# Zero matmuls ahead of the first projection, its first weight slabs split in three pieces, and a convolution moved ahead of a key norm

**Trace summary.** How to read it: one execution, slowest core, us unless ns; L and a number is a source line. 1 busy time by engine, 2 the same in 40 slices (tenths; PEclk the granted TensorE clock), 3 DMA queues, 4 the chain that set the end, 5 groups by cost and what they waited for, 6 DMA issues and landing times.

```text
span 560.8 us, 10461 instructions; the slowest of 8 cores (556.8 to 560.8 us)
## 1 busy us (share of the span) xinstructions
PE 546.4 (97%) x4277; PEld 515.3 (92%) x4277; DVE 240.8 (43%) x531; ACT 221.3 (39%) x381; POOL 87.6 (16%) x175
## 2 busy tenths in 40 slices
PE   3999999999899999999999999999999999999998
PEld 3999998998676767999999999999999999999998
DVE  3888654956457584134333310022713333432000
ACT  4955429588988572432212211033224212221000
POOL 0057123224130000211111101000011111111000
PEclk9999999999899999999999999999999999999999
DMA  8943002142756399999889889888688999888850
GB/s 200 321 153 114 5 35 75 50 152 82 266 224 223 124 280 314 301 325 337 275 283 293 268 274 296 275 270 275 200 250 269 305 319 299 279 279 275 284 173 17
DMA packets 38255, 126.70 MB, mean 226 GB/s; under 512 B 4672, under 2 KB 8256, under 8 KB 37696
## 3 DMA queue, kind: packets, MB, share of 16 engines
q1 hardware_dynamic: 37920, 121.85, 67.9%
q0 software_dynamic: 288, 4.19, 2.1%
HBM read 119.00 MB, written 7.02 MB: 225 GB/s over the span
## 4 chain that ended last, share of the span: by engine, by line
PE 88%; ACT 4%; DVE 3%; DMA 2%; issue 1%; SPq 1%; ACTq 0%; DVEq 0%
PE psum L801 59%; PE psum L611 12%; PE psum L650 6%; DMA x_window<-x 2%; PE psum L744 2%; PE psum L759 1%; PE psum L695 1%; PE psum L665 1%; PE psum L777 1%; PE psum L732 1%; DVE xc_then_h L1357 1%; DVE window_sums L1472 1%; ACT xn_window_split L997 1%; ACT window_squares L1000 1%; ACT lru_i L932 0%
## 5 line engine op out<-in xcount | busy, mean ns | idle before, releaser
L801 PE MATMUL psum<-xn_a,slab_whole 128*128 128x138 f32 (+1 forms) x1536 | 181.8, 281 | 0.0
L801 PEld LDWEIGHTS psum<-xn_a,slab_whole 128*128 128x128 f32 x1536 | 181.4, 190 | 0.0
L801 PE MATMUL psum<-hidden,slab_whole 128*128 128x138 f32 x768 | 90.6, 281 | 0.0
L801 PEld LDWEIGHTS psum<-hidden,slab_whole 128*128 128x128 f32 x768 | 90.4, 190 | 0.0
L611 PE MATMUL psum<-xn_window_split,slab_hi 128*128 128x344 f32 (+1 forms) x288 | 69.7, 322 | 0.0
L1136 ACT ACTIVATE gate_conv<-gate_padded,params 128x142 f32<-128x142 f32 x48 | 24.2, 505 | 95.6 <-DVE gate_padded L1621 95.6
L1608 DVE TENSOR_TENSOR x_residual<-x_residual,psum 128x138 f32<-128x138 f32 (+1 forms) x32 | 9.2, 299 | 106.0 <-PE psum L801 97.0
L1618 DVE TENSOR_TENSOR gate_padded<-psum,rms_scale_own 128x132 f32<-128x132 f32 (+1 forms) x48 | 14.2, 295 | 92.4 <-PE psum L801 87.2
L611 PEld LDWEIGHTS psum<-xn_window_split,slab_hi 128*128 128x128 f32 x288 | 50.3, 189 | 1.2 <-issue 1.1
L611 PE MATMUL psum<-xn_window_split,slab_lo 128*128 128x344 f32 (+1 forms) x144 | 46.3, 322 | 0.0
L1294 POOL TENSOR_TENSOR gate_scaled<-gate_conv,rms_scale_own 128x132 f32<-128x132 f32 x48 | 21.2, 441 | 151.6 <-ACT gate_conv L1142 151.6
(11 more groups left out here) (206 smaller groups left out, 688.7 us busy)
## 6 DMA issues: line engine op xcount, KB each, us to landing
slab_whole<-slabs SPq DMA_DIRECT2D x176, 512.0 KB, 5.6
slab_raw<-slabs SPq DMA_DIRECT2D x18, 512.0 KB, 5.0
x_window<-x SPq DMA_DIRECT2D x8, 517.0 KB, 11.8
k_pages_of_sequence<-slab_raw SPq DMA_DIRECT2D x1, 2048.0 KB, 7.1
v_pages_of_sequence<-slab_raw SPq DMA_DIRECT2D x1, 2048.0 KB, 7.7
k_pages<-k_pages_of_sequence SPq DMA_DIRECT2D x1, 2048.0 KB, 10.9
v_pages_then_tokens<-v_pages_of_sequence SPq DMA_DIRECT2D x1, 2048.0 KB, 12.6
out_cv<-v_tokens_odd SPq DMA_DIRECT2D x2, 512.0 KB, 6.9
```

What stands on the lines that cost most here:

```text
L801: mm = pe.matmul(out[:, first:T], w.whole_block(n + r, k), src[:, r * KT + k, first:T], start=start and r == 0 and i == 0, stop=stop and last)
```

**Old kernel.**

| what | value |
|---|---|
| median of 3 runs | 562.75 us |
| the profiled execution: its own time, its span | 562.6 us, 560.8 us |
| TensorE busy (share of the span) | 546.4 us (97%) |
| VectorE, ScalarE, GpSimd busy | 43%, 39%, 16% |
| share of TensorE in the chain that ended last | 88% |
| TensorE's idle times by releaser: high part of the first slab piece (from the start) | 8.7 us |
| the same: last convolution, `xc_then_h` L1357 | 2.4 us, once |
| the same: no releaser shown, L777 | 0.8 us, once |
| 24 gate matmuls (L665) of channel group 2, at 118.23 us | 1.98 us |
| granted TensorE clock from 146 to 160 us, mean | 0.88 |

**Computes.**

```python
def rglru(xc, h0, w_r, b_r, w_i, b_i, lam):
    ...
    r = jax.nn.sigmoid(jnp.einsum('bthc,hcd->bthd', xf, w_r.astype(jnp.float32)) + b_r)
    i = jax.nn.sigmoid(jnp.einsum('bthc,hcd->bthd', xf, w_i.astype(jnp.float32)) + b_i)
    log_a = -C_LRU * r * jax.nn.softplus(-lam.astype(jnp.float32))
    a = jnp.exp(log_a).reshape(b, t, W_B)
    u = (jnp.sqrt(-jnp.expm1(2.0 * log_a)) * (i * xf)).reshape(b, t, W_B)
    ...
    _, h = lax.associative_scan(_lin_combine, (a, u), axis=1)

def even_mixer(xn, h0, conv_buf, attend, w_in, gq, gk, sb_bias, w_conv, b_conv, w_r, b_r, w_i, b_i, lam, w_out):
    proj = xn @ w_in
    q, k, v, xb, gb = jnp.split(proj, [W_A, 2 * W_A, 3 * W_A, 3 * W_A + W_B], axis=-1)
    q = rmsnorm(q.reshape(b, t, H_A, HD_A), gq)
    k = rmsnorm(k.reshape(b, t, H_A, HD_A), gk)
    ...
    xc, new_buf = causal_dwconv(xb, conv_buf, w_conv, b_conv)
    h, h_last = rglru(xc, h0, w_r, b_r, w_i, b_i, lam)
    o_b = h * jax.nn.gelu(gb)
    out = jnp.concatenate([o_a, o_b], axis=-1) @ w_out
```

**Modification.** GpSimd clears the buffer `v_tail`, and TensorE multiplies it five times into a spare bank before `first_x`. The first two slabs come in two pieces of 256 columns and a rest of 512, instead of one piece and a rest of 768; x slices 2 and 3 are now loaded ahead of the rests. ScalarE makes the high part of one second piece and of both rests. The three column sums run together at the end of `first_x`. `conv(3)` moves ahead of the last two gate tiles and of `key_norm(2)`; the two small copies of each convolution's last rows go behind its taps; the low part of the last key squares moves from GpSimd to VectorE; `q_squares` moves behind `value_block(0)` on ScalarE.

```diff
-PIECE = 2 * P
+PIECE, PIECES = 2 * P, 2
...
             for k in range(KT):
                 sp.dma_start(x_raw[:, k, :], dram["x"][:, k, :]).then_inc(x_in[k], 16)
                 if k == 0:
-                    w.load_piece(sp, 0)
-                    w.load_piece(sp, 1)
-                elif k == 1:
+                    w.load_piece(sp, 0, 0)
+                    w.load_piece(sp, 1, 0)
+                if k == 1:
+                    w.load_piece(sp, 0, 1)
+                    w.load_piece(sp, 1, 1)
+                elif k == 3:
                     w.load(sp, 0)
                     w.load(sp, 1)
...
             def first_x():
+                pe.wait_ge(zeros_ready, 1)
+                for _ in range(5):
+                    pe.matmul(ps[:, 7, :], v_tail[:, 0:P], v_tail[:, :], start=True, stop=True)
                 for k in range(KT):
...
-                        if k == 0 and s == 0:
-                            pe.wait_ge(w.piece_hi, j + 1)
-                        elif k == 0 and s == 1:
-                            pe.wait_ge(w.piece_lo, j + 1)
-                        elif k == 2 and s == 0:
+                        if k in (0, 2) and s == 0:
+                            pe.wait_ge(w.piece_hi[j][k // 2], 1)
+                        elif k in (0, 2) and s == 1:
+                            pe.wait_ge(w.piece_lo[j][k // 2], 1)
+                        elif k == 4 and s == 0:
                             pe.wait_ge(w.hi_ready, j + 1)
-                        elif k == 2 and s == 1:
+                        elif k == 4 and s == 1:
                             w.ready(pe, j)
...
-                        if last and (j, s) == (1, 0):
-                            window_sums(0, 2)
...
-                window_sums(2, 3)
+                window_sums()
...
                 act.wait_ge(a_ready, j + 1)
+                act.wait_ge(pk_copied, 2 * j + 2)
                 act.activation(xb[:, j, 0:W], at[:, :], ACT.Square).then_inc(asq_ready, 1)
...
                 if k == 1:
+                    w.piece_hi_act(act, 1, 1)
+                elif k == 3:
                     w.split_hi(act, 1)
...
             head_scales("ks", 2)
-            q_squares()
             head_scales("ks", 3)
             act.wait_ge(rcol_ready, 1)
             value_block(0)
+            q_squares()
             value_block(1)
...
+            pool.memset(v_tail[:, :], 0.0).then_inc(zeros_ready, 1)
...
             gated_input(2)
-            k_squares_low(3)
...
                 o.after()
-                o.did(dve.tensor_copy(pk[:, j, 0, :], xb[:, j, LRU_PAD + SEQ - 3:LRU_PAD + SEQ]))
-                o.did(dve.tensor_copy(pk[:, j, 1, :], xb[:, j, XB - 3:XB]))
                 o.did(dve.tensor_scalar(xc[:, :], xb[:, j, 3:XB], column("w_conv", 12 + j), column("b_conv", j),
...
+                dve.tensor_copy(pk[:, j, 0, :], xb[:, j, LRU_PAD + SEQ - 3:LRU_PAD + SEQ]).then_inc(pk_copied, 1)
+                dve.tensor_copy(pk[:, j, 1, :], xb[:, j, XB - 3:XB]).then_inc(pk_copied, 1)
...
                                          ).then_inc(gain_ready, 1)
+                if j == 2:
+                    k_squares_low(3)
...
                 if k == 1:
-                    w.split_first_hi(dve)
-                    w.split_lo_dve(dve, 1)
+                    w.piece_hi_dve(dve, 0, 1)
+                    w.piece_lo_dve(dve, 0, 1)
+                    w.piece_lo_dve(dve, 1, 1)
                     continue
...
+                if k == 3:
+                    w.split_lo_dve(dve, 1)
-            minus_lambda()
...
+            minus_lambda()
...
             recur(2)
+            conv(3)
             own_columns(gate_own[:, 2, :], ("g", 2, 0))
             own_columns(gate_own[:, 3, :], ("g", 3, 0))
             key_norm(2)
-            conv(3)
             key_norm(3)
             recur(3)
             query_norm()
```

More of the change, by code:

```diff
@@ L148, in __init__ @@
             sem(n) for n in ("slab_hi_ready", "slab_lo_ready_dve", "slab_lo_ready_pool", "slab_of_tile_used"))
-        self.piece_in = [sem(f"first_piece{n}_in") for n in range(FIRST_SLABS)]
-        self.piece_hi, self.piece_lo = sem("first_piece_hi"), sem("first_piece_lo")
+        self.piece_in, self.piece_hi, self.piece_lo = (
+            [[sem(f"piece{at}_of_slab{n}_{what}") for at in range(PIECES)] for n in range(FIRST_SLABS)]
+            for what in ("in", "hi", "lo"))
         self.last_use = slab_uses()
-        self.next = dict(act=1, dve=0, pool=FIRST_SLABS)
+        self.next = dict(act=0, dve=0, pool=FIRST_SLABS)
     def load(self, sp, n):
@@ L156, in load, with piece, load_piece, piece_hi_dve @@
             self.wait_raw_free(sp, n - RING)
-        first = PIECE if n < FIRST_SLABS else 0
+        first = PIECES * PIECE if n < FIRST_SLABS else 0
         sp.dma_start(self.raw[:, n % RING, first:D], self.slabs[n][:, first:D]).then_inc(self.loaded[n % RING], 16)
[L160 to L169, removed]
+    def piece(self, part, n, at):
+        return part[:, n, at * PIECE:(at + 1) * PIECE]
+    def load_piece(self, eng, n, at):
+        eng.dma_start(self.piece(self.raw, n, at), self.slabs[n][:, at * PIECE:(at + 1) * PIECE]
+                      ).then_inc(self.piece_in[n][at], 16)
+    def piece_hi_dve(self, dve, n, at):
+        dve.wait_ge(self.piece_in[n][at], 16)
+        dve.tensor_copy(self.piece(self.hi, n, at), self.piece(self.raw, n, at)).then_inc(self.piece_hi[n][at], 1)
+    def piece_hi_act(self, act, n, at):
+        act.wait_ge(self.piece_in[n][at], 16)
+        act.activation(self.piece(self.hi, n, at), self.piece(self.raw, n, at), ACT.Copy).then_inc(self.piece_hi[n][at], 1)
+    def piece_lo_dve(self, dve, n, at):
+        dve.wait_ge(self.piece_hi[n][at], 1)
+        dve.tensor_tensor(self.piece(self.lo, n, at), self.piece(self.raw, n, at), self.piece(self.hi, n, at).bitcast(F32),
+                          ALU.subtract).then_inc(self.piece_lo[n][at], 1)
     def wait_lo(self, eng, n):
@@ L195, in load_whole @@
         sp.dma_start(self.whole[:, (i + RING) % WHOLE, :], self.slabs[n]).then_inc(self.whole_loaded[i % WHOLE], 16)
-    def split_first_hi(self, dve):
-        dve.wait_ge(self.loaded[0], 16)
-        dve.tensor_copy(self.hi[:, 0, PIECE:D], self.raw[:, 0, PIECE:D]).then_inc(self.hi_ready, 1)
     def split_hi(self, act, upto):
@@ L204, in split_hi @@
             act.wait_ge(self.loaded[r], 16 * (n // RING + 1))
-            if n == 1:
-                act.wait_ge(self.hi_ready, 1)
             if n >= RING:
                 self.wait_used(act, n - RING)
-            first = PIECE if n < FIRST_SLABS else 0
+            first = PIECES * PIECE if n < FIRST_SLABS else 0
             act.activation(self.hi[:, r, first:D], self.raw[:, r, first:D], ACT.Copy).then_inc(self.hi_ready, 1)
@@ L217, in _split_lo @@
             eng.wait_ge(self.hi_ready, n + 1)
-            part = slice(PIECE, D) if n < FIRST_SLABS else cols
+            part = slice(PIECES * PIECE, D) if n < FIRST_SLABS else cols
             eng.tensor_tensor(self.lo[:, r, part], self.raw[:, r, part], self.hi[:, r, part].bitcast(F32), ALU.subtract
@@ L467, in build @@
             "pk_ready", "vz_ready", "v_squares", "v_sums", "v_scale_ready", "vtok_ready", "ws_ready"))
-        u_ready, mixed_odd, stored = sem("u_ready"), sem("mixed_odd"), sem("stored")
+        pk_copied = sem("conv_rows_copied")
+        u_ready, mixed_odd, stored, zeros_ready = sem("u_ready"), sem("mixed_odd"), sem("stored"), sem("zeros_ready")
         block = ctx.enter_context(nc.Block())
@@ L524, in _ @@
             sp.dma_start(dram["out_h"], h_own[:, :, :]).then_inc(stored, 16)
+            sp.wait_ge(pk_copied, 8)
             sp.dma_start(dram["out_conv"], pk[:, :, :, :]).then_inc(stored, 16)
@@ L593, in first_x, with window_sums @@
                                 banks.fill(mm, ("x", j, c))
-                window_sums(2, 3)
-            def window_sums(first, end):
+                window_sums()
+            def window_sums():
                 pe.wait_ge(const_in, 16 * 4)
                 pe.wait_ge(sq_added, KT - 1)
-                for c, (a, b) in list(enumerate(CUT))[first:end]:
+                for c, (a, b) in enumerate(CUT):
                     banks.wait_free(pe, ("sum", c))
@@ L1362, in conv, with k_squares_low @@
                         step.then_inc(xc_ready, 1)
+                dve.tensor_copy(pk[:, j, 0, :], xb[:, j, LRU_PAD + SEQ - 3:LRU_PAD + SEQ]).then_inc(pk_copied, 1)
+                dve.tensor_copy(pk[:, j, 1, :], xb[:, j, XB - 3:XB]).then_inc(pk_copied, 1)
+            def k_squares_low(j):
+                dve.wait_ge(head_sq_hi, j + 1)
+                dve.wait_ge(head_sq_lo, j)
+                dve.tensor_tensor(kq[:, 1, :], nb[:, j % 2, :], kq[:, 0, :].bitcast(F32), ALU.subtract
+                                  ).then_inc(head_sq_lo, 1)
             def recur(j):
@@ L1450, in own_columns @@
                 banks.take(dve.tensor_tensor(dst, banks.out(key)[:, 0:T], rb0[:, OWN:WIN], ALU.mult), key)
```

(5 more changed lines are left out.)

**Predicted.** TensorE, busy for 97% of the span, was taken to bound the kernel, so only its idle or half-clock time could be won. 1.0 + 2.0 = 3.0 us off 562.75 gave 559.7 us, between 557.6 and 561.8.

**Effect.** The kernel now needs 0.62% less time.

The changed kernel takes 558.88 us (median of 6 runs), beside 562.51 us for the kernel before: a ratio of 0.9938 with a 95% interval from 0.9925 to 0.995, or 3.5 us less. The profiled execution took 559.5 us, its slowest core (core 3) spans 557.7 us; in the profile of before the slowest was core 5.

The account below looks back on a forecast made before the run.

Parts of the forecast that it names:

- The zeros save 2 us and half of it comes back, 1.0 us net: At the start, the raised clock saves about 2 us in the first slice; waits near slices 2 and 4 leave 1.0.
- The risk that the prediction put first: Strongest way to the other side: zeros overrun the first slice and the delayed scalar chain starves the logits, giving 563.5 us.
- The wait of 2.39 us shrinks by 1.6 us: TensorE's wait for the last convolution, which starts 1.6 us sooner when moved ahead of the gate tiles and key norm.
- The gates run in 3.29 us and will run in 1.98: The 24 gate matmuls behind the last convolution: most of their slow stretch goes, 1.3 us and some on the next tile.
- The chain on ScalarE starts no sooner and caps the second part at about 2 us: Query squares wait for the key norm; 2.8 us of slack before the logits and a 0.7 us delay limit the gain.
- the second part: Gain from moving the last convolution forward: over 3 us for TensorE, counted as 2.0 us.
- The cap: Limit of about 2 us on the last convolution's gain, from 2.8 us of slack between query norm and logits.
- From there TensorE is bound by its own work: From the logits on, TensorE's own work sets the time; no gain or loss was sized there.
- The sum of 3.0 us: Whole kernel: 1.0 us at the start plus 2.0 us at the last convolution, off 562.75 us.

**Why the prediction was right, and which of its steps missed.**

The change saves 3.5 us of 562.5 (ratio 0.9938, 0.9925 to 0.995), where 3.0 us was forecast; the 558.9 us measured lie inside the forecast range. **The main cause is that TensorE, which bounds the kernel, lost two stretches of idle or slow time: 1.3 us at the start and, behind the last convolution, a wait of 2.6 us that became 0.9 us and with it a fall of the clock that had slowed the slowest core.** About 1.1 us of this was given back at a new wait ahead of the attention logits. Each half was tested by taking it away: without the zeros the changed kernel took 561.4 us, with the convolution put back 561.9 us, against 559.5 us with both (all three beside 563.6 us for the kernel before). In the mean of the cores the two cost 1.5 and 1.3 us of the 3.4 us that the change saves there.

Point by point:

- *The zeros save 2 us and half of it comes back, 1.0 us net.* Measured 1.3 us, in the mean of the cores. The reasoning held more strictly than it was put: the zeros alone gave nothing (563.9 beside 563.6 us), since TensorE then waits for slice 2, and the pieces and loads alone shortened the first stretch by 0.3 us of 27.2. Only together they gave 1.45 us. Slice 2 came 2.0 us sooner in the mean of the cores, where 1.5 us was expected. What was not foreseen is where part was lost: with the three column sums together, the last sum waits for ScalarE to read the first one's bank, and ScalarE stands behind the split of slabs 2 and 3, whose DMA is late on some cores. That wait was 1.0 and 0.8 us on two of the eight profiled cores and 0.2 us or none on the others. The risk that the prediction put first, zeros that overrun the first slice, showed in small: on two of the eight cores the first real matmul came 1.6 and 1.9 us after ScalarE began the slice, with TensorE still on the zeros, and 1.2 us after it on the other six.
- *The wait of 2.39 us shrinks by 1.6 us.* It shrank to 0.9 us, by 1.6 us in the mean: the stretch from the third tile of the recurrence branch to the gates lost 1.7 us, of which 1.5 us came back with the convolution alone put back.
- *The gates run in 3.29 us and will run in 1.98.* They do, but this step took one core for all. Of the eight cores of the profiled execution of the kernel before, three had slow gates behind the wait (3.2 to 3.7 us) and five had not (2.1 us), and in the runs made later 172 of 304 cores had a granted clock below 1. The saving in the mean is 0.6 us on the gates, while the slowest core, which makes the time, was such a core in 36 of 38 runs of the kernel before; in 28 runs on one chip such cores took 560.4 us in the mean and the others 558.8 us. In the changed kernel it was 1 core of 88. So the clock counts for an estimated 1.6 us at most of the time, more than the mean shows. On the three slow cores the granted clock reads 1.00 during the whole wait and 0.53, 0.64 and 0.61 in the mean of the gates' stretch: it fell to the lower of its two levels (1.2 GHz; 0.50 from 147 to 149 us on the slowest core) only once the gates were running, and was back at the upper (2.4 GHz) by 150 us. The Trainium skill (TensorE: Matmul & The Clock Gate, Part 1: The HAM clock gate) says that half rate is the array's default state and that activity releases it. The traces agree: without the zeros the first matmuls of 346 columns took 0.29 us each, later ones and those behind the zeros 0.16. The same section of the Trainium skill says that what watches the activity runs freely and does not start anew with a kernel. That equal waits left some cores at full speed is in line with this, but no run here tests it by itself.
- *The chain on ScalarE starts no sooner and caps the second part at about 2 us.* The first half held: the query norm ended 0.6 us later, where the prediction put 0.7 us without a row for it. The cap held only for cores like the one that was read. The three cores with slow gates had 2.2 to 2.8 us of slack ahead of the logits, and this part gained 2.2 us on them; the five others had 1.4 us, and it gained 0.6. The logits now wait for the chain, 1.1 to 1.2 us on every core, which is the other half of the risk that the prediction put first, and a test showed the price. With the query squares in a buffer of their own, so that ScalarE need not wait for the key norm, that wait was 0 on every core and the mean core was 1.3 us faster, side by side on one chip.
- *From there TensorE is bound by its own work.* Nearly: TensorE waits for the residual input at the start of the dense tiles, 0.2 and 1.0 us on two cores before, 0.5 and 1.5 us on two of the changed kernel (2.4 us on one in a later execution), and not at all on the others; this was not tried.

The sum of 3.0 us against 3.5: the start was sized at 1.0 us and gave 1.3. The second part was sized at 2.0 us and gave 2.2 on cores whose gates had been slow, 0.6 on the others, 1.2 in the mean of the eight profiled cores. The first kind of core makes the time, which is why 1.3 and 2.2 add up to about the measured 3.5 us; the prediction had read such a core without knowing that there were two kinds, and that much of its nearness is luck. In the mean of the eight cores the span fell by 2.8 us, of which 2.5 us stood at the logits; no run isolates the last 0.3 us.

**What to carry to other kernels.**

A wait of the bounding engine costs its length and, on TensorE, sometimes a slow stretch behind it; look at all cores before you price that stretch, because here the slowest core was nearly always one that had it. Warming the clock paid here only where the operands of the next steps arrived in time: move loads and warm-up together. When work is moved ahead of another on one engine, follow what waited for the other: here the key norm held ScalarE for 3.0 us, and another buffer for the query squares gave 1.3 us back.

**What the runs showed of the hardware.**

A wait of about 2.5 us by TensorE was followed by a lower granted clock on about half of the cores (49 of 88 with the convolution put back, 172 of 304 in the kernel before); waits of 0.9 and 1.2 us, 20 us apart, on 1 of 88. These counts take a core's mean clock over its whole span, which does not say where it fell; in the three traces that have the long wait, the eleven cores below 1 are the eleven whose gates took 2.9 to 3.7 us, and on the thirteen others they took 2.0 to 2.1 us. At the start the granted clock reads 1.00 throughout, though without zeros matmuls of 346 columns took 0.29 us each (three from 8.34 to 9.20 us), against 0.16 us later; there the lower level (1.2 GHz) is to be read from the durations alone.

The low part of the last key squares moved from GpSimd to VectorE, 2.12 us to 1.23 us, and VectorE as a whole was busy no longer for it (240.8 us before, 240.3 us after). In the kernel before, an operation of one column on VectorE took 1.99 us while GpSimd's ran, and 1.99 to 2.01 us on every core (timeline of before, then of after):

```profile
132.51 2.12 POOL L1194 TENSOR_TENSOR k_squares_split<-head_scale,k_squares_split 128x1034 fp32r<-128x1034 f32 x1 [2.95 <-ACT k_squares_split L965]
...
132.66 1.99 DVE L1370 TENSOR_TENSOR h_term<-lru_a,params 128x1 f32<-128x1 f32 x1
```

```profile
132.33 1.23 DVE L1378 TENSOR_TENSOR k_squares_split<-head_scale,k_squares_split 128x1034 fp32r<-128x1034 f32 x1
...
133.47 0.15 DVE L1389 TENSOR_TENSOR h_term<-lru_a,params 128x1 f32<-128x1 f32 x1
```

Without GpSimd's beside it, it takes 0.15 us. The Trainium skill (SBUF — State Buffer, Terms) says that VectorE and GpSimd share a pair of ports by an exclusive lock, held for a whole instruction, and that the loser blocks. The trace agrees: VectorE's operation ends with GpSimd's instruction, at 134.6 us.
